# Forming the product of the inverse and the keys ahead of the state in a gated delta rule, with the per-token scalings on GpSimd

### What is the reference?

```python
def gated_delta_rule(q, k, v, g, beta):
    # blocks of CHUNK positions; g = cumsum(g) in a block
    decay = jnp.exp(jnp.where(tri_incl, g[..., :, None] - g[..., None, :], -jnp.inf))
    k_beta = k * beta[..., None]
    lower = jnp.where(tri_strict, jnp.einsum('bhncd,bhnsd->bhncs', k_beta, k) * decay, 0.0)
    rhs = jnp.concatenate([v * beta[..., None], k_beta * jnp.exp(g)[..., None]], axis=-1)
    sol = lax.linalg.triangular_solve(lower, rhs, left_side=True, lower=True, unit_diagonal=True)
    u, w = sol[..., :dv], sol[..., dv:]
    qk = jnp.einsum('bhncd,bhnsd->bhncs', q, k) * decay
    q_dec = q * jnp.exp(g)[..., None]
    k_tail = k * jnp.exp(g_last[..., None] - g)[..., None]

    def step(state, xs):
        qd, kt, ui, wi, qki, gl = xs
        v_new = ui - jnp.einsum('bhck,bhkv->bhcv', wi, state)
        o = jnp.einsum('bhck,bhkv->bhcv', qd, state) + jnp.einsum('bhcs,bhsv->bhcv', qki, v_new)
        state = state * jnp.exp(gl)[..., None, None] + jnp.einsum('bhck,bhcv->bhkv', kt, v_new)
        return state, o
```

### What does the change do?

In each round the keys, scaled by token into a new tile `kb`, are multiplied with the inverse (`pA`, then copied with the sign changed over `kb`), and the new values are accumulated in `pB` from two groups of products: `en` with `bv`, and, for r > 0, `kb` with `st`. The product of keys and state during level 3 and VectorE's subtraction go away. The scalings of `bv` and `kt` go from ScalarE to GpSimd, which also scales `kb`, and GpSimd masks `et` by a triangle of ones in place of the -1e30 that VectorE added ahead of the exponential. Two more gaps, and GAP, TAP and XN are laid out anew; the sums of GAP and TAP stay 96 and 47.

```diff
-        GAP = [16, 17, 4, A_, B_, A_, B_, 1, B_] + [A_, B_] * 2 + [6, 8, 8]
-        TAP = [2, 4, 0] + [1, 2] * 2 + [2, 3] * 3 + [0, 13, 7]
+        GAP = [16, 13, 4] + [A_, B_] * (LEVELS - 1) + [4, 5, 7, 7, 0]
+        TAP = [2, 4, 0] + [1, 2] * 2 + [2, 3] * 3 + [0, 4, 5, 6, 5]
...
 # TensorE
-                    if lv == 3 and r:
-
-                        pe.wait_ge(S("qk"), 2 * R + 2)
-                        for j, d, hh, c in prob:
-                            ins = pe.matmul(pA[:, j, :], kT[:, hh, c * P:(c + 1) * P], st[:, j, :], start=True,
-                                            stop=True)
-                        ins.then_inc(S("ks"), 1)
...
                 pe.wait_ge(S("u12s"), R + 1)
-                if r:
-                    pe.wait_ge(S("rhs"), 2 * ((NC - 1) * half + r))
-                else:
-                    pe.wait_ge(S("bv"), R + 1)
+                pe.wait_ge(S("kb"), R + 1)
+                pe.wait_ge(S("qk"), 2 * R + 2)
                 for j in range(J):
-                    ins = pe.matmul(pB[:, j, :], en[:, j, :], bv[:, j, :], start=True, stop=True)
+                    ins = pe.matmul(pA[:, j, :], kb[:, j, :], en[:, j, :], start=True, stop=True)
+                ins.then_inc(S("wt"), 1)
+                gap(R, 15)
+                pe.wait_ge(S("bv"), R + 1)
+                pe.wait_ge(S("wtcp"), R + 1)
+                wait(pe, "s_upd", (NC - 1) * half + r)
+                for j in range(J):
+
+                    ins = pe.matmul(pB[:, j, :], en[:, j, :], bv[:, j, :], start=True, stop=r == 0)
+                    if r:
+                        ins = pe.matmul(pB[:, j, :], kb[:, j, :], st[:, j, :], start=False, stop=True)
                 ins.then_inc(S("vn"), 1)
-                gap(R, 15)
+                gap(R, 16)
...
+                gap(R, 17)
...
 # ScalarE
-                    if lv == 1:
-                        by_token(bv, vtok, 1, done).then_inc(S("bv"), 1)
-                    if lv == 2 and r < NC - 1:
-                        by_token(kt, ktok, 4, done[1:]).then_inc(S("kt"), 1)
...
+                act.wait_ge(S("wt"), R + 1)
+                act.activation(kb[:, 0:HH], pA[:, 0:HH], ACT.Copy, scale=-1.0)
+                act.activation(kb[:, HH:J], pA[:, HH:J], ACT.Copy, scale=-1.0).then_inc(S("wtcp"), 1)
...
 # VectorE
-            XN = (4, 6, 8, 10, 12, 13, 14, 15)
+            XN = (4, 6, 8, 10, 12, 14, 16, 17)
...
-                for d in range(2):
-                    sl = slice(d * HH, d * HH + HH)
-                    ins = dve.scalar_tensor_tensor(et[:, sl], et[:, sl], 0.0, past[d].unsqueeze(1).to_broadcast([P, HH, P]),
-                                                   ALU.min, ALU.add)
-                ins.then_inc(S("pre"), 1)
+                dve.tensor_scalar(et[:], et[:], 0.0, None, ALU.min).then_inc(S("pre"), 1)
...
-                        dve.wait_ge(S("et"), R + 1)
+                        dve.wait_ge(S("etm"), R + 1)
...
-                    if lv in (3, 4) and r:
-
-                        dve.wait_ge(S("ks"), (NC - 1) * half + r)
-                        dve.wait_ge(S("bv"), R + 1)
-                        dve.wait_ge(S("g_k"), 1)
-                        for j in range((lv - 3) * HH, (lv - 2) * HH):
-                            ins = dve.scalar_tensor_tensor(bv[:, j], pA[:, j], scal(3, j), bv[:, j], ALU.mult, ALU.subtract)
-                        ins.then_inc(S("rhs"), 1)
...
 # GpSimd
                 level(1)
+                pool.wait_ge(S("et"), R + 1)
+                for d in range(2):
+                    s = slice(d * HH, d * HH + HH)
+                    ins = pool.tensor_tensor(et[:, s], et[:, s], tri[d].unsqueeze(1).to_broadcast([P, HH, P]), ALU.mult)
+                ins.then_inc(S("etm"), 1)
                 level(2)
...
-                for lv in range(3, LEVELS):
-                    level(lv)
+                level(3)
+                pool.wait_ge(S("g_k"), 1)
+                wait(pool, "s", (NC - 1) * half + r)
+                wait(pool, "vn", R)
+                for dst, src, k, name, lv in ((kb, ktok, 3, "kb", 4), (bv, vtok, 1, "bv", 5), (kt, ktok, 4, "kt", 6)):
+                    if name == "kt" and r == NC - 1:
+                        continue
+                    if name != "kb":
+                        wait(pool, "o", R)
+                    for d in range(2):
+                        ins = pool.tensor_tensor(dst[:, d * HH:d * HH + HH], src[:, :, chunk(d, r), :], toks(k, d),
+                                                 ALU.mult)
+                    ins.then_inc(S(name), 1)
+                    if lv < LEVELS:
+                        level(lv)
```

More of the change, by code:

```diff
@@ L41 @@
 POOL_W = (2, 4, 8, 16)
+NEG = -1e30
 EPS = 1e-6
@@ L51 @@
 C_ID, C_ONE, C_TRI, C_LVL, C_I64 = 0, P, 2 * P, 4 * P, 4 * P + 2 * LEVELS * W64
-C_BAND = C_I64 + W64
-C_END = C_BAND + 2 * P
-NEG = -1e30
+C_END = C_I64 + W64
 def constant_table():
@@ L74, in constant_table @@
     c[:, C_I64:C_I64 + W64] = row == col
-    c[:, C_BAND:C_END] = np.where(c[:, C_TRI:C_TRI + 2 * P] > 0, 0.0, NEG)
     return c
@@ L171, in build @@
         id64 = consts[:, C_I64:C_I64 + W64]
-        past = [consts[:, C_BAND + d * P:C_BAND + (d + 1) * P] for d in range(2)]
         def v(name, t):
@@ L196, in build @@
         yb = at("yb", J * W64, shape=[P, J, W64])
+        kb = at("kb", J * P, shape=[P, J, P])
         bv = at("bv", J * P, shape=[P, J, P])
@@ L1341, in qkv @@
                             act.wait_ge(S("bv"), 4)
+                            act.wait_ge(S("kb"), 4)
                             act.wait_ge(S("kt"), NC - 1)
@@ L1388, in delta @@
                 half, r = divmod(R, NC)
[L1390 to L1400, removed]
                 act.wait_ge(S("pre"), 3 * R + 1)
@@ L1429, in delta @@
                 gap(R, 13)
+                act.wait_ge(S("wt"), R + 1)
+                act.activation(kb[:, 0:HH], pA[:, 0:HH], ACT.Copy, scale=-1.0)
+                act.activation(kb[:, HH:J], pA[:, HH:J], ACT.Copy, scale=-1.0).then_inc(S("wtcp"), 1)
                 gap(R, 14)
+                gap(R, 15)
                 act.wait_ge(S("vn"), R + 1)
[L1432 to L1435, removed]
+                act.activation(bv[:, 0:HH], pB[:, 0:HH], ACT.Copy)
+                act.activation(bv[:, HH:J], pB[:, HH:J], ACT.Copy).then_inc(S("vcp"), 1)
+                gap(R, 16)
+                gap(R, 17)
             qkv(0)
@@ L2021, in delta @@
                 dve.tensor_scalar(en[hi_, HH:J, lo_], c1[hi_, HH:J], -1.0, None, ALU.mult).then_inc(S("u12s"), 1)
-                gap(R, 14)
+                for g in range(14, 17):
+                    gap(R, g)
                 dve.wait_ge(S("o"), R + 1)
@@ L2369, in delta, with toks @@
                 half, r = divmod(R, NC)
+                def toks(k, d):
+                    q = d * 8 + HH * half
+                    return gat[:, k, chunk(d, r), q:q + HH].unsqueeze(2).to_broadcast([P, HH, P])
                 def level(lv):
```

### What does the profiler show before the change?

The page is one execution under the profiler, slowest core; times in us unless marked ns, Lnnn a source line. Parts: engine busy times, 40 slices in busy tenths (PEclk is TensorE's granted clock), DMA queues, the critical chain, the costliest instruction groups (busy, mean ns, idle before and its releaser), DMA issues.

```text
span 2335.5 us, 34901 instructions
## 1 busy us (share of the span) xinstructions
PE 2223.9 (95%) x14254; PEld 1855.8 (79%) x14254; DVE 1283.6 (55%) x1904; ACT 827.3 (35%) x1273; POOL 193.9 (8%) x136
## 2 busy tenths in 40 slices
PE   6999888899799999999999999999999989999998
PEld 4878777778787878888888788888888678888887
DVE  3578799997655546544443354444226845444423
ACT  4345433325443323332322353233224444232322
POOL 0100222120321100100000010000000210000000
PEclk7999899999899999999999989999999988999999
DMA  4232111112111124333232313323322112323331
GB/s 139 88 111 81 37 55 43 54 51 77 33 43 42 56 73 149 117 99 99 91 120 90 105 55 99 99 91 114 99 65 81 37 46 63 97 92 98 114 99 49
DMA packets 56058, 189.88 MB, mean 81 GB/s; under 512 B 6272, under 2 KB 8576, under 8 KB 55936
## 3 DMA queue, kind: packets, MB, share of 16 engines
q1 hardware_dynamic: 53056, 182.88, 24.4%
q10 hardware_dynamic: 2880, 5.24, 0.6%
HBM read 178.66 MB, written 9.44 MB: 81 GB/s over the span
## 4 chain that ended last, share of the span: by engine, by line
PE 81%; DVE 12%; issue 3%; ACT 2%; DMA 1%; SPq 0%; POOL 0%; DVEq 0%; ACTq 0%; POOLq 0%
PE pg L606 68%; PE pC L852 3%; DVE cpad L1751 2%; DVE w_lo L1675 2%; DVE oT L1751 1%; PE pB L852 1%; PE pB L637 1%; PE pC L644 1%; ACT w_hi L1143 1%; DVE sacc L1861 1%; DVE cacc L1751 1%; PE pA L684 1%; PE pB L668 0%; PE pB L644 0%; DVE a_lo L1730 0%
## 5 line engine op out<-in xcount | busy, mean ns | idle before, releaser
L606 PE MATMUL pg<-a_hi,w_hi 128*128 128x512 f32 (+1 forms) x1984 | 781.7, 394 | 19.1 <-DVE a_lo L1730 11.5
L606 PE MATMUL pg<-a_hi,w_lo 128*128 128x512 f32 (+1 forms) x1984 | 772.8, 390 | 0.0
L606 PE MATMUL pg<-a_lo,w_hi 128*128 128x512 f32 (+1 forms) x1984 | 772.1, 389 | 0.0
L1675 DVE TENSOR_TENSOR w_lo<-w_raw,w_hi 128x1024 fp32r<-128x1024 f32 (+3 forms) x299 | 387.5, 1296 | 424.3 <-ACT w_hi L1143 424.2
L1143 ACT ACTIVATE w_hi<-w_raw 128x1024 fp32r<-128x1024 f32 (+3 forms) x299 | 329.6, 1102 | 660.5 <-PE pg L606 639.1
L606 PEld LDWEIGHTS pg<-a_hi,w_hi 128*128 128x128 f32 x1984 | 381.4, 192 | 98.0 <-issue 13.4
L606 PEld LDWEIGHTS pg<-a_hi,w_lo 128*128 128x128 f32 x1984 | 380.7, 192 | 73.6 <-issue 1.2
L606 PEld LDWEIGHTS pg<-a_lo,w_hi 128*128 128x128 f32 x1984 | 381.6, 192 | 70.7 <-issue 0.7
L606 PE MATMUL pg<-h_hi,w_hi 128*128 128x512 f32 (+1 forms) x572 | 215.7, 377 | 0.6 <-DVE w_lo L1675 0.6
L606 PE MATMUL pg<-h_hi,w_lo 128*128 128x512 f32 (+1 forms) x572 | 214.3, 375 | 0.0
L606 PE MATMUL pg<-h_lo,w_hi 128*128 128x512 f32 (+1 forms) x572 | 212.6, 372 | 0.0
(11 more groups left out here) (349 smaller groups left out, 2335.8 us busy)
## 6 DMA issues: line engine op xcount, KB each, us to landing
w_raw<-in_w_gu SPq DMA_DIRECT2D x132, 512.0 KB, 3.5
w_raw<-in_w_in SPq DMA_DIRECT2D x74, 512.0 KB, 3.5
w_raw<-in_w_dn SPq DMA_DIRECT2D x48, 704.0 KB, 4.0
spill_g<-tmp ACTq DMA_DIRECT2D x16, 256.0 KB, 2.0
w_raw<-in_w_co SPq DMA_DIRECT2D x8, 512.0 KB, 3.6
w_raw<-in_w_do SPq DMA_DIRECT2D x8, 512.0 KB, 3.8
w_raw<-in_w_wo SPq DMA_DIRECT2D x8, 512.0 KB, 4.1
w_raw<-in_w_pg SPq DMA_DIRECT2D x8, 512.0 KB, 7.0
```

The lines of the kernel that those rows point to most:

```text
L606: ins = pe.matmul(dst[:, cols], w_of(w, n % 2, k), b(k)[:, cols], start=first and q == 0, stop=last and q == len(todo) - 1)
L1675: dve.tensor_tensor(w_lo[:, n % 2, 0:c], w_raw[:, n % 4, 0:c], w_hi[:, n % 2, 0:c].bitcast(F32), ALU.subtract).then_inc(S("w_lo"), 1)
```

### How long did it take before?

| | |
|---|---|
| time, median of 3 runs | 2335.93 us (2335.7 to 2337.43) |
| the profiled execution | 2337.43 us, span 2335.5 us |
| TensorE busy | 2223.9 us (95%) |
| VectorE busy | 1283.6 us (55%) |
| ScalarE busy | 827.3 us (35%) |
| GpSimd busy | 193.9 us (8%) |

### What was predicted before the run?

TensorE was taken to set the pace in the eight rounds, with VectorE nearly as full in the first half. The terms 14.4 + 8 + 4 + 8 - 12 gave 22 us more, so 2358 us, range 2342 to 2374.

### Faster or slower?

Change in run time: +1.5%.

The changed kernel took 2366.85 us (median of 4, 2361.48 to 2373.47) against 2335.81 us (2327.77 to 2337.43). It is slower by about 31 us, inside the range that was predicted. Over all 22 executions of the changed kernel (mean 2368.6 us) it took 1.0148 times as long, with a 95% interval of 1.0128 to 1.0168, which is about 35 us; the experiments are compared by such ratios.

A forecast was written before the change was run, and what follows sets the result against it.

The forecast's parts named there:

- GpSimd's price: Four full rounds: GpSimd's doubled work slows VectorE's taps, 4.2 us less 2.2 us saved, about 2 us a round, 8 us.
- The product on TensorE: Eight added products of kb with en each round on TensorE, 1.80 us a round, 14.4 us in all.
- The wait ahead of it: Between yf and u12s, with five fillers gone, TensorE waits about 1 us longer for VectorE's en: 8 us over the rounds.
- The thinner gap ahead of level 0: Four fillers leave the gap before level 0; about half of 1.06 us a round shows, 4 us.
- The return through a lighter VectorE: More taps in the longer tail, fewer ahead of the next round's first subtraction: 12 us back from TensorE's idle time.
- The other outcome that the prediction named: ScalarE's and VectorE's relief saves about 18 us of TensorE idle, outweighing 14.4: 2332 us; chances 0.05 faster, 0.06 within 0.2%.

### Why was the prediction right, and which of its terms were not?

The prediction was slower, 2358 us with a range of 2342 to 2374; the kernel took 2366.85 us. The direction and the range held, but several terms of the sum did not.

**The main cause is GpSimd's added work, which holds up VectorE in the first four rounds.** With the mask put back on VectorE and the three scalings on ScalarE, and all else of the change kept, the kernel took 2348.3 us, 1.0068 times its own before, against 1.0148 with the change: about 19 us of some 35 (0.0148 x 2336). The first four rounds came down from 278.1 to 260.7 us, the last four stayed (241.1 and 240.7 us). In the first four VectorE also does the convolution and has no slack (busy for 56.8 of 60 us before); in the last four it is busy for half the time (31.6 of 60 us), and the same work of GpSimd costs nothing. From the other side, the mask and two of the scalings added to the kernel before made its first four rounds 11.6 us longer.

How it reaches TensorE can be followed to the tenth of a microsecond in round 2. TensorE waits there for VectorE's updates of `ub`, the tile that the next product of the inversion reads. Ahead of the first update, six steps of the convolution (taps) and `tb`, another operand, took from 395.11 to 403.79 us, 8.68 us, with GpSimd's mask beside them, and from 389.97 to 396.59 us, 6.62 us, without it: 2.06 us. TensorE's wait there was 3.99 and 1.92 us: 2.07 us. Ahead of the update for level 4 of the inversion, `w_lo` (a part of a weight of the fillers) and two taps took 4.08 us (420.86 to 424.94) beside the scaling of `kt` and 2.47 us (412.38 to 414.85) without: 1.61 us. TensorE's wait was 2.24 and 0.64 us: 1.60 us.

The clock adds to it. This is the busy time of the engines and the granted clock from the wait of 3.99 us on, in the changed kernel:

```profile
core 0: us, PE busy (x) PEld busy (x) DVE busy (x) ACT busy (x) POOL busy (x), PEclk, DMA share, GB/s
399.40:404.60 5.20, 1.22 (x8) 0.69 (x5) 5.20 (x5) 0.09 (x1) 3.92 (x3) 0.95 0.13 50
404.60:408.50 3.90, 3.89 (x36) 2.96 (x36) 2.68 (x2) 0.60 (x1) 3.86 (x3) 0.50 0.44 139
408.50:412.70 4.20, 4.20 (x69) 3.69 (x68) 1.66 (x3) 0.00 (x0) 4.20 (x4) 0.71 0.00 0
412.70:418.00 5.30, 5.30 (x105) 4.30 (x104) 4.95 (x7) 0.60 (x1) 4.06 (x4) 1.00 0.01 3
```

TensorE had been idle for most of the first of these stretches, and came back at a granted clock of 0.50, the level of 1.2 GHz. The level of the inversion that followed took 8.13 us (404.61 to 412.74), the one after it at full clock 5.35 us (412.74 to 418.09). Without GpSimd's work the same level, after a wait of 1.92 us, took 6.84 us.

Waits and clock together make up the whole difference in the first half. These are the four rounds from their first filler on, with GpSimd's work and then with it put back:

```profile
249.85:524.34 274.49, 241.43 (x2993) 201.69 (x2992) 239.55 (x348) 74.38 (x103) 93.73 (x62) 0.94 0.14 45
256.39:511.42 255.03, 233.98 (x2993) 195.34 (x2992) 228.38 (x352) 100.05 (x191) 49.66 (x32) 0.98 0.15 49
```

Of the 19.5 us between them, TensorE was idle for 12.0 us (33.1 against 21.1) and busy for 7.5 us longer with as many matmuls, at a granted clock of 0.94 against 0.98. The waits for `ub` fell by 10.0 us (18.4 to 8.4) and those for GpSimd's own `ls` by 2.0 us (5.9 to 3.9), which is the 12.0 us.

**The step that failed: GpSimd's price.** The prediction took a third of the 12.5 us that GpSimd works more in a round, set 2.2 us of saved work of VectorE against it, and spread the rest, 2 us a round, 8 us in all. Runs give 17 to 19 us. The error was to net it against work saved elsewhere in the round: the taps that slow down stand in VectorE's queue directly ahead of the updates of `ub`, for which TensorE has nothing more to do. There the whole delay shows, and the clock after it. Without the netting the third comes to 16.8 us over four rounds, near to what the runs give, but that is luck, as the third was misread. It rests on six taps that took 6.11 us before, 1.02 us each, and GpSimd was at work for only part of that time, as its row of the kernel before shows:

```profile
323.63 3.43 POOL L2378 TENSOR_TENSOR ls<-lc,consts 128x512 f32<-128x512 f32 x2 [42.86 <-ACT lc L1413]
```

VectorE lost 2.0 us (6.11 less 6 x 0.68) to 3.43 us of GpSimd, 0.6 for each microsecond and not a third. In the changed kernel it lost 4.0 us (8.76 us from 395.11 to 403.87, less 7 x 0.68) to 6.74 us of GpSimd, 0.6 again. The round as a whole loses less than that rate would give, as not all of GpSimd's work falls beside such steps.

The Trainium skill, "SBUF — State Buffer", section "Who interferes with whom", says that a VectorE instruction with two inputs in SBUF contends with a GpSimd instruction that reads SBUF, and one with at most one such input doesn't, outside the two-port modes. The trace agrees: the tap, which reads two tensors in SBUF, took a mean of 1.18 us (7.09 for six) with GpSimd at work beside most of them and 0.68 us (3.40 for five) alone, while the update of `ub`, which reads one tensor in SBUF and one in PSUM, took 0.69 us at 410.54 us, beside GpSimd's `ls` and `kb`, and 0.67 us at 424.94 us, after GpSimd had finished. The same page of the Trainium skill, section "SBUF: two separate sides", calls the shared ports an exclusive lock for the whole instruction, with the loser fully blocked. The rows bear it out: `tb` began at 402.13 us, GpSimd's mask ended at 403.32 us, and `tb`, which takes 0.68 us alone, ended only at 403.87 us.

**The product on TensorE, priced at 14.4 us.** Right in size. With GpSimd's work put back, TensorE was still busy for 13.6 us more over the eight rounds than in the kernel before (6.8 us in each half). With the product and its copy left out and GpSimd's work kept, the last four rounds were 8.0 us shorter (four times 1.80 us is 7.2) and the first four, from the first filler on, 6.1 us, as other waits took 2.9 us there. The whole kernel came to 1.0113 of before, 0.35% or about 8 us less than with the product, so there the gain shows only in part.

**The wait ahead of it, 8 us.** Near: TensorE waited for `en` there for 4.2 and 2.9 us in the two halves, 7.1 us, against 0.9 us in all ahead of the one product that stood there before.

**The thinner gap ahead of level 0, 4 us.** No run shows it: with the fillers put back as they were up to gap 12, but for one more in gap 7, the kernel took 2367.7 us, 1.0153, no less. The layout moves waits from one step to another.

**The return through a lighter VectorE, 12 us.** Too large: the waits for `qd` and `oT`, around the start of a round, that it should close fell by 5.7 us, from 10.3 to 4.6 us.

With GpSimd's work put back, what is left of the change cost 16.3 us in the rounds (7.2 and 9.1). The prediction's other four terms came to 14.4 us (14.4 + 8 + 4 - 12): a gap and a return that were both too large cancelled there, which is luck. The 9 us by which the forecast was short come from GpSimd's term. How much of the 16.3 us the new layout of VectorE's taps holds isn't known, as no run put it back.

The other outcome that the prediction named, that ScalarE and VectorE gain more by giving up work than TensorE loses, did not come about: ScalarE was busy for 21.2 and 33.0 us in 60 before and had time to spare, and giving it back its scalings, behind the split of the weight, and VectorE its mask made the kernel faster (1.0068 against 1.0148).

### What carries over to other kernels?

Moving work to an idle engine isn't free where that engine and a loaded one get in each other's way, as GpSimd and VectorE's taps did here: look which steps of the loaded engine fall into the added busy time, and whether a step that TensorE waits for stands behind them in the queue. A lost microsecond is priced at that step, not as an average over the round. An engine with much idle time can still be put into the critical chain by the place of an operation in its queue.

### What was not expected of the hardware?

Where a scaling stands in ScalarE's queue was worth more than which engine does it: with the mask back on VectorE and all scalings on ScalarE, the kernel took 1.0174 of before when the eight scalings of `kb` (2.44 us a round) stood in level 3, ahead of the split of a weight into `w_hi` and `w_lo`, and 1.0068 one level later, behind that split. Rounds 0 to 3 differ by 14.3 us (275.0 and 260.7) and rounds 4 to 7 by 9.9 us (250.6 and 240.7). With the scalings ahead, ScalarE held up `w_hi`, VectorE stood still 4.82 us for it in round 6, and TensorE 1.66 us behind VectorE.
